# Order of the first loads and splits in a two-stage decoder layer kernel: x ahead of the first weight chunk

**Profile.** How to read it: one execution, slowest core, us unless ns; L and a number is a source line. 1 busy time by engine, 2 the same in 40 slices (tenths; PEclk the granted TensorE clock), 3 DMA queues, 4 the chain that set the end, 5 groups by cost and what they waited for, 6 DMA issues and landing times.

```text
span 1428.7 us, 18807 instructions
## 1 busy us (share of the span) xinstructions
PE 1370.7 (96%) x6453; PEld 962.5 (67%) x6453; DVE 890.6 (62%) x1671; ACT 682.8 (48%) x1043; POOL 325.4 (23%) x204
## 2 busy tenths in 40 slices
PE   6999999999999999999989999999999999999984
PEld 5778777567776588644467677776767676777731
DVE  3343465556575676668667676766767676767546
ACT  4453554545555641210145656656565656566510
POOL 1000000000000000001114343444444343434570
PEclk9999999999999999999999999999999999999996
DMA  9621221222322616724259999999999999999792
GB/s 315 182 75 59 61 75 51 89 78 92 114 64 57 238 68 220 265 89 165 68 222 362 372 360 370 357 379 354 379 358 365 359 357 359 358 371 356 286 362 107
DMA packets 106640, 329.25 MB, mean 230 GB/s; under 512 B 17936, under 2 KB 57424, under 8 KB 82000
## 3 DMA queue, kind: packets, MB, share of 16 engines
q1 hardware_dynamic: 79600, 269.37, 50.1%
q0 software_dynamic: 25472, 58.76, 12.1%
q10 hardware_dynamic: 1504, 0.30, 0.1%
HBM read 317.89 MB, written 44.04 MB: 253 GB/s over the span
## 4 chain that ended last, share of the span: by engine, by line
PE 87%; DVE 7%; ACT 3%; issue 2%; POOL 1%; DMA 0%; ACTq 0%; DVEq 0%; POOLq 0%
PE bank L1974 15%; PE bank L1952 8%; PE bank L1950 8%; PE bank L1951 8%; PE bank L1605 8%; PE bank L1607 8%; PE bank L1606 8%; PE bank L1868 4%; PE bank L1885 4%; PE bank L1676 3%; PE bank L1695 2%; PE bank L1712 2%; PE bank L1766 2%; PE bank L1896 2%; ACT floats L881 1%
## 5 line engine op out<-in xcount | busy, mean ns | idle before, releaser
L1339 DVE TENSOR_TENSOR halves<-floats,halves 128x4096 fp32r<-128x4096 f32 x64 | 283.2, 4425 | 152.6 <-ACT halves L987 152.6
L712 POOL DMA_INDIRECT y_rows<-floats,small x64 | 204.3, 3193 | 339.6 <-ACT floats L1021 311.3
L1950 PE MATMUL bank<-halves,halves 128*128 128x512 f32 x512 | 231.9, 453 | 3.1 <-DVE halves L1442 1.7
L1974 PE MATMUL bank<-floats,floats 128*128 128x512 f32 x512 | 230.5, 593 | 2.6 <-DVE floats L1502 2.6
L987 ACT ACTIVATE halves<-floats 128x4096 fp32r<-128x4096 f32 x64 | 231.7, 3621 | 0.0
L1605 PE MATMUL bank<-halves,halves 128*128 128x512 f32 (+3 forms) x552 | 206.3, 374 | 4.0 <-DVE halves L1091 1.7
L1607 PE MATMUL bank<-halves,halves 128*128 128x512 f32 (+3 forms) x552 | 201.8, 366 | 0.0
L1952 PE MATMUL bank<-halves,halves 128*128 128x512 f32 x512 | 201.7, 394 | 0.0
L1606 PE MATMUL bank<-halves,halves 128*128 128x512 f32 (+3 forms) x552 | 201.5, 365 | 0.0
L1951 PE MATMUL bank<-halves,halves 128*128 128x512 f32 x512 | 200.0, 391 | 0.0
L1974 PEld LDWEIGHTS bank<-floats,floats 128*128 128x128 f32 x512 | 92.6, 191 | 94.8 <-issue 91.7
(11 more groups left out here) (255 smaller groups left out, 1887.0 us busy)
## 6 DMA issues: line engine op xcount, KB each, us to landing
floats<-in_exp_w_gate_dram SPq DMA_DIRECT2D x64, 1024.0 KB, 5.2
floats<-in_exp_w_up_dram SPq DMA_DIRECT2D x64, 1024.0 KB, 8.0
floats<-in_exp_w_down_dram SPq DMA_DIRECT2D x64, 1024.0 KB
floats<-in_w_in_dram SPq DMA_DIRECT2D x24, 1024.0 KB, 5.5
floats<-in_nsa_w_k_dram SPq DMA_DIRECT2D x4, 1024.0 KB, 13.1
floats<-in_nsa_w_v_dram SPq DMA_DIRECT2D x4, 1024.0 KB, 10.2
gate_rows<-floats POOLq DMA_DIRECT2D x16, 256.0 KB, 3.8
floats<-gate_rows SPq DMA_DIRECT2D x4, 1024.0 KB, 20.3
```

Of the source, the lines that this page charges most:

```text
L712: pool.indirect_dma_start(y_dram, bass.IndirectOffsetOnAxis(ap=idyr[0:CAP, r:r + 1], axis=0), y[0:CAP, r % 2, :], None, bounds_check=last_ ...
L1339: dve.tensor_tensor(gu_lower(r), gu_raw(r), gu_upper(r), ALU.subtract).then_inc(e_lower, 1)
L1950: mm(dst, xgh[:, r % 2, k, :], wh[:, :, k, :], start=(k == 0), stop=False)
L1974: last = mm(bank[5 + half][:, :], hT[:, r % 2, k, :], dn[:, k, 512 * half:512 * half + 512], start=(k == 0), stop=(k == NF - 1))
```

**Timings so far.**

| | before |
|---|---|
| time, median of 3 runs | 1430.28 us (1429.56 to 1432.81) |
| profiled execution: its own time, its span | 1430.43 us, 1428.7 us |
| TensorE busy | 1370.7 us (96%) |
| TensorE in the chain that ended last | 87% |
| VectorE, ScalarE, GpSimd busy | 62%, 48%, 23% |
| TensorE busy from 700 to 1400 us | 688.01 of 700 us |
| ScalarE issues its ten loads; table load | 0.83 to 6.48 us; 6.51 to 7.79 us |
| GpSimd's second constant; its thirteenth | ready at 1.56 us; 6.38 us |

**Reference program.**

```python
def reference(x, p, w_in, ...):
    for i in range(DEPTH):                       # DEPTH = 1, x is (1, 512, 1024)
        proj = x @ w_in[i]                       # w_in[i] is (1024, 6680)
        (q_a, kc_a, vc_a, ks_a, vs_a, kw_a, vw_a, g_a,
         q_b, k_b, v_b, q_c, k_c, v_c, g_m) = jnp.split(proj, split_points, axis=-1)
        o_a = nsa_attention(...)                 # needs the compressing weights w1, w2 and pe
        o_b = banded_gqa(..., sinks=swa_sinks[i])
        lam = exp(sum(lq1 * lk1)) - exp(sum(lq2 * lk2)) + lambda_init
        o_c = diff_attention(q_c, k_c, v_c, lam, lambda_init, slopes_c, diff_norm_g[i])
        merged = ...                             # gates, three branch products
        x = layer_norm(ALPHA * x + merged @ w_out[i], ...)
        x = layer_norm(ALPHA * x + moe(x, ...) + gate * (p[i] @ W_pp), ...)
    return x
```

**Patch.** SyncE issues the four tiles of x first, then the first chunk in two halves of four row tiles each, chunks 1 and 2, and then the ten small loads, which ScalarE issued before. ScalarE and VectorE make the halves of x first and then those of the first chunk, in two parts. They go on to chunk 1, whose lower half VectorE makes ahead of the work on the constants lq. The first product waits for the first part of the chunk, its fifth row tile for the second. TensorE's transposes wait for two constants of GpSimd.

```diff
 # SyncE
-            load_chunk(0)
             for i in range(NT):
                 sp.dma_start(x0[:, i, :], A["x"][0, i * P:(i + 1) * P, :]).then_inc(x_in[i], 16)
+
+            for half, arrived in enumerate((first_half_in, w_in[0])):
+                a, b = IN_CHUNKS[0][0]
+                rows = slice(4 * half, 4 * half + 4)
+                sp.dma_start(chunk(0)[:, rows, :], w_rows[:, rows, a:b]).then_inc(arrived, 16)
             for n in range(1, NSLOT):
                 load_chunk(n)
+            sp.dma_start(pe_raw[0:32, 0, :], ...).then_inc(const_in, 16)
...
+            with nc.allow_non_contiguous_dma(reason="a column of 128 gains"):
+                sp.dma_start(gcol, A["diff_norm_g"][0].rearrange("(p o) -> p o", o=1)).then_inc(const_in, 16)
             for w, src in enumerate((w1k, w1v)):
 # ScalarE
-            act.dma_start(pe_raw[0:32, 0, :], ...).then_inc(const_in, 16)
...
-            split_upper(0)
 
             for n in range(2 * NT):
                 act.wait_ge(group_done, n + 1)
                 i, half = n // 2, n % 2
                 act.activation(xh[:, 4 * half:4 * half + 4, i * P:(i + 1) * P],
                                group_bank(n)[:, :].rearrange("p (k t) -> p k t", k=4), ACT.Copy).then_inc(group_out, 1)
+            for half, arrived in enumerate((first_half_in, w_in[0])):
+                act.wait_ge(arrived, 16)
+                rows = slice(4 * half, 4 * half + 4)
+                act.activation(upper(0)[:, rows, :], chunk(0)[:, rows, :], ACT.Copy).then_inc(upper_ready, 1)
+            split_upper(1)
...
-            split_upper(1)
             act.wait_ge(lam_dot, 1)
             act.activation(lamt[:, 2:4], lamt[:, 0:2], ACT.Exp).then_inc(lam_exp, 1)
 # VectorE
-                dve.wait_ge(upper_ready, n + 1)
+                dve.wait_ge(upper_ready, n + 2)
...
-            split_lower(0)
 
             for n in range(2 * NT):
...
+            for half in range(2):
+                dve.wait_ge(upper_ready, half + 1)
+                rows = slice(4 * half, 4 * half + 4)
+                dve.tensor_tensor(lower(0)[:, rows, :], chunk(0)[:, rows, :], upper(0)[:, rows, :],
+                                  ALU.subtract).then_inc(lower_ready, 1)
+            split_lower(1)
 
             dve.wait_ge(const_in, 16 * 10)
...
-            for n in range(1, 4):
+            for n in range(2, 4):
                 split_lower(n)
 # TensorE
-            pe.wait_ge(pool_const, 13)
+            pe.wait_ge(pool_const, 2)
...
-                pe.wait_ge(lower_ready, c + 1)
+                first = n == G0
+                pe.wait_ge(lower_ready, 1 if first else c + 2)
+                if first:
+                    pe.wait_ge(x_low, 2 * NT)
...
                     last = products(dstb[:, :], [lambda k, a=a: a[:, k, col:col + P] for a in w_halves],
-                                    [lambda k, a=a: a[:, k, :] for a in (xh, xl)])
+                                    [lambda k, a=a: a[:, k, :] for a in (xh, xl)],
+                                    ready={4: (lower_ready, 2)} if first else None)
```

More of the change, by code:

```diff
@@ L292, in build @@
         const_in = sem("const_in")
+        first_half_in = sem("first_half_in")
         w_in = [sem(f"w_in{s}") for s in range(NSLOT)]
@@ L505, in load_chunk @@
                     c0 += b - a
-            load_chunk(0)
             for i in range(NT):
                 sp.dma_start(x0[:, i, :], A["x"][0, i * P:(i + 1) * P, :]).then_inc(x_in[i], 16)
+            for half, arrived in enumerate((first_half_in, w_in[0])):
+                a, b = IN_CHUNKS[0][0]
+                rows = slice(4 * half, 4 * half + 4)
+                sp.dma_start(chunk(0)[:, rows, :], w_rows[:, rows, a:b]).then_inc(arrived, 16)
             for n in range(1, NSLOT):
                 load_chunk(n)
+            sp.dma_start(pe_raw[0:32, 0, :], A["nsa_pe_k"][0].rearrange("(l two) d -> l (two d)", two=2)).then_inc(const_in, 16)
+            sp.dma_start(pe_raw[0:32, 1, :], A["nsa_pe_v"][0].rearrange("(l two) d -> l (two d)", two=2)).then_inc(const_in, 16)
+            for w, name in enumerate(("nsa_w2_k", "nsa_w2_v")):
+                sp.dma_start(w2[:, 128 * w:128 * w + 128].rearrange("p (f d) -> p f d", f=2),
+                             A[name][0].rearrange("(f p) d -> p f d", p=P)).then_inc(const_in, 16)
+            sp.dma_start(sinks, A["swa_sinks"][0:1, :].to_broadcast([P, 8])).then_inc(const_in, 16)
+            for n, name in enumerate(("diff_lq1", "diff_lk1", "diff_lq2", "diff_lk2")):
+                sp.dma_start(lq[:, n, :], A[name][0:1, :].to_broadcast([P, DH])).then_inc(const_in, 16)
+            with nc.allow_non_contiguous_dma(reason="a column of 128 gains"):
+                sp.dma_start(gcol, A["diff_norm_g"][0].rearrange("(p o) -> p o", o=1)).then_inc(const_in, 16)
             for w, src in enumerate((w1k, w1v)):
@@ L776, in _ @@
         def _(act):
[L778 to L788, removed]
             def split_upper(n):
```

**After the run.** About level: a run takes 0.24% less time than it did.

The changed kernel took 1427.34 us, median of 20 runs (1421.59 to 1431.99), beside 1430.61 us for the kernel before (median of 20 runs, 1425.59 to 1433.4). The ratio is 0.9976 with a 95% interval of 0.9967 to 0.9986: 3.4 us less, between 2.0 and 4.7 of 1430.6. The profiled execution took 1428.62 us, its span is 1426.9 us.

A forecast was written before the change was run, and what follows sets the result against it. TensorE, busy 96% of the span, was taken as the bound: first product at about 13.4 instead of 16.9 us, 3.5 us less, 3.3 expected to arrive. Forecast 1427.0 us, 8 times in 10 between 1425.3 and 1429.2.

The forecast's parts named there:

- only the start of the first product counts: TensorE, busy 96% of the span, hardly waits after its first product; what that start gains should reach the end.
- The time of the first product, 13.4 us: Head of the kernel: TensorE's first product starts at about 13.4 us instead of 16.9, 3.5 us less.
- all of x landed at 9.4 us: Loads at the head: by the GB/s curve of before, all of x (2.1 MB) is there at about 9.4 us.
- a lag of 1.3 us: Loads: the first 1.57 MB had moved by about 6.9 us and were seen at 8.28, some 1.3 us later.
- the last eight transposes take 1.2 us: TensorE, last tile of x: eight transposes take 1.2 us (16 in 2.36), then copy and subtraction 0.6 each.
- 11.9 was said: Head of the kernel: x is split at about 11.9 us, after its last copy and subtraction.
- the first product waits for half a chunk only: First half chunk: ScalarE's part ends near 12.2 us, VectorE's near 13.3; second half, wanted 2.8 us later, is in time.
- The small loads behind 5.2 MB: Small loads land near 22 us; should they take until 29, TensorE stands 6 to 7 us, kernel about 1433.5 us.

**Why the prediction was right in its sum, and which of its steps missed.**

**The main cause.** The kernel became 3.4 us faster (2.0 to 4.7) because TensorE's first product of the projection starts at 13.36 us instead of 16.89, 3.53 us earlier, and nearly everything behind it is bound by TensorE. What moved it is that x is loaded ahead of the first chunk of weights. With the first chunk loaded ahead of x again, and all other parts of the change kept, the first product started at 16.81 us and the kernel took 1430.97 us, ratio to the kernel before 1.0001 (0.9988 to 1.0013). That alone is not enough: in the kernel before with only these loads exchanged, where ScalarE and VectorE still take the chunk ahead of x, the first product started at 26.36 us and the kernel was 9.3 us slower, ratio 1.0065 (1.0051 to 1.0080). Moved by -3.5, -0.1 and +9.5 us, the first product took the kernel's time along by -3.4, +0.1 and +9.3 us (ratio less one, times the time of before).

**That only the start of the first product counts: held.** The lead was 3.5 us at the first product and 3.5 us at the products with the compressing weights w1 (46.7 against 50.2 us). In the two profiled executions it was 1.9 us at the router, the product that chooses the experts (579.7 against 581.6 us). Behind a wait of 1.7 us the granted clock was 0.57 from 80 to 84 us in the changed kernel's execution, and 1.00 from 84 to 88 us, behind the same wait, in that of before. Nothing ties that fall to the change: of seven kernels traced, each once, the stretch from the products with w1 to the router took 531.4 us in three and 532.9 to 533.0 in four; kernels with x loaded first were in both sets, and the kernel with the chunk ahead of x again, whose wait fell within 0.1 us of that of before, lost its clock where the kernel before kept it. One trace of each cannot exclude that the change makes the fall more or less frequent; the timed medians, 3.27 us apart over 20 executions each, do not show the lead lost.

**The time of the first product, 13.4 us, was right (13.36), but two steps inside it missed, and that they cancelled is luck.** The prediction had all of x landed at 9.4 us from the GB/s of the kernel before and a lag of 1.3 us between bytes moved and data seen. Those GB/s reach 1.57 MB at 6.75 us and not at 6.9, so the lag by them is 1.5. Measured, the last tile was issued at 2.2 us and landed 6.2 us later, at 8.4. It also had the last eight transposes take 1.2 us right behind the landing, then one copy and one subtraction, from the pace of the later transposes of the kernel before. Measured, TensorE made its first twenty at 0.22 us each, until 9.0 us, and only the rest at 0.11. So TensorE's own pace, not the arrival of the last tile, held the train, and behind it VectorE's subtractions of 0.62 to 0.69 us, the last five of them back to back from 8.84 us; the last ended at 12.12 us where 11.9 was said. The trace of before had shown this pace (its first sixteen transposes took 3.33 us, its last sixteen 2.36), and the prediction used the lower figure only. With twelve transposes of no use put ahead of x, the fast pace came near 7 us and the first product started at 12.95 us, which shows that the pace had a share of 0.4 us (one trace).

**That the first product waits for half a chunk only: held.** ScalarE's part of the first half ended at about 11.9 us (12.2 said) and VectorE's near 13.3, as said. The second half was there in time for the fifth row tile. What the cut in halves is worth was not tried alone: ScalarE ended the second half at 12.95 us, and VectorE's 2.29 us for a whole chunk behind that would put the first product near 15.3 us, an estimate from these rows.

**The small loads behind 5.2 MB, which were to be the danger: as described, without harm.** They were in hand at 20.73 us (22 said), ScalarE emptied the first product's bank from 21.48 us on, and TensorE wanted it back near 24.4. What the prediction did not count is that their place was a gain in itself: with the small loads on ScalarE again the first product started 0.69 us later and the products with w1 1.6 us later, since the ten loads kept ScalarE from its first copy until 7.29 us and the chunk's second half from landing until 15.25. Nor did it price the wait for two constants instead of thirteen: undone alone, it put the first product at 14.99 us, 1.6 us later. Both are first starts of one trace each, without timed medians. These parts do not add up with the order of the loads: with the chunk loaded ahead of x, all of them together moved the first product by 0.08 us.

**What to carry to other kernels.**

At the head of a kernel, write down the train from the first byte to the first full product, and load first the operand with the longer train behind it (here transposes, copies and subtractions in turn), the one with the shorter train second. Change the order of the loads and the order of the engines' instructions together: engines that run in program order turn a load that was moved back into a wait for all that stands behind it. Here the loads exchanged alone cost 9.3 us, part of which is that the chunk landed later than expected. Once the big operand is early, go on to the small waits that it used to hide (a constant, a table load, a queue of small loads), and judge gains of a few us by first starts in the traces, with the median of many runs for the sum.

**What the runs showed of the hardware that was not expected.**

- TensorE's first transposes in each execution took 0.21 to 0.23 us each, later ones 0.11 at best, while the column of the granted clock showed 1.00 throughout: at the head of a kernel that column did not tell the pace, the starts of the instructions did. The pace changed near 9.0 us in the changed kernel, whose first transpose came at 4.52 us, near 7 us when TensorE had been busy from 1.6 us on, and near 12.4 us when its first transpose came at 7.96. The first start alone does not set it: with thirteen constants waited for the first transpose came at 6.45 us and the pace changed near 9.0, while in the kernel before with only the loads exchanged it came at 6.44 and the pace was still slow at 10.1 us, and slow again (0.23 us) at 21.3 us after a wait of 11.18. The Trainium skill says on the page "TensorE: Matmul & The Clock Gate", Part 1, that the lower clock is the default and that activity releases the higher one; the factor of two and the earlier change after earlier work agree, the two starts near 6.4 us are left unexplained, and that it is the clock is argued here from the pace and not seen in the granted clock.
- Later falls do show in that column. After a wait of 1.7 us near 80 to 94 us the granted clock was down to 0.50 to 0.53 over 2 us in four of seven traces and stayed at 1.00 in three; matmuls then started 0.43 us apart instead of 0.23, at a price of 1.6 us. Before the first product TensorE stood for 3 us in both the changed kernel, where the clock stayed at 1.00, and the one with twelve transposes ahead, where it was 0.52 from 14 to 17.5 us; the latter was also run on another chip than the other experiments. What decides between them was not settled.
- The spread of the runs goes with this clock: of the 20 runs of the changed kernel the fastest, 1421.59 us, had a mean granted clock of 0.993 and the slowest, 1431.99 us, one of 0.986; the correlation of time and clock over the 20, worked out from their list, is -0.95. A correlation does not say which comes first. That spread of 10 us is three times the effect of the change.
- Ten small loads of 0.30 MB in 1,504 packets, some 200 bytes each, issued by ScalarE instead of last by SyncE, lowered what the DMA engines moved between 9 and 13 us from 351 to 236 GB/s and came with a delay of over 3 us for a 512 KB load on the other queue (from at most 11.9 to 15.25 us). The Trainium skill names, on the page "DMA: Bandwidth & Descriptors", Specifications, 512 bytes as the least transfer for full rate; the drop agrees with that, while which part of the delay is packet size and which is the sharing of the engines between two queues was not tried.
